# Expert code of a two-layer decoder on TensorE: branches regrouped by parity, and the stream aligned ahead of the seeds

**Profile.** How to read it: one execution, slowest core, us unless ns; L and a number is a source line. 1 busy time by engine, 2 the same in 40 slices (tenths; PEclk the granted TensorE clock), 3 DMA queues, 4 the chain that set the end, 5 groups by cost and what they waited for, 6 DMA issues and landing times.

```text
span 1292.7 us, 17645 instructions
## 1 busy us (share of the span) xinstructions
PE 1094.8 (85%) x6296; PEld 557.6 (43%) x6297; DVE 349.0 (27%) x841; ACT 186.1 (14%) x376; POOL 4.6 (0%) x13
## 2 busy tenths in 40 slices
PE   7999978899977769678899997899999877766685
PEld 5676543344432334233577653444444333332232
DVE  0764650111111111112366453112012111111113
ACT  3233310000010000001323330011001000001000
POOL 0000000000000000000000000000000000000000
PEclk9999998899998889889899998899999988888888
DMA  9914399899999999999931534177999999999995
GB/s 374 390 66 177 130 425 426 365 417 426 427 426 430 427 428 427 428 400 421 419 158 66 194 130 199 74 317 315 426 404 429 428 428 427 428 428 427 428 402 221
DMA packets 37032, 444.65 MB, mean 344 GB/s; under 512 B 4352, under 2 KB 4608, under 8 KB 6144
## 3 DMA queue, kind: packets, MB, share of 16 engines
q1 hardware_dynamic: 35840, 439.91, 81.4%
q0 software_dynamic: 1152, 4.19, 0.8%
HBM read 443.04 MB, written 1.05 MB: 344 GB/s over the span
## 4 chain that ended last, share of the span: by engine, by line
PE 58%; DMA 36%; issue 4%; DVE 2%; ACT 0%; DVEq 0%; SPq 0%
DMA ring<-in_w_down_dram 36%; PE lo L613 13%; PE lo L625 10%; PE acc L524 9%; PE acc L502 5%; PE lo L600 5%; PE lo L732 3%; PE acc L588 3%; PE acc L690 2%; PE lo L588 1%; PE acc L566 1%; PE lo L554 1%; PE acc L486 1%; PE lo L790 1%; PE lo L543 1%
## 5 line engine op out<-in xcount | busy, mean ns | idle before, releaser
L625 PE MATMUL lo<-ring,work 128*32 128x512 f32 x2096 | 265.1, 652 | 135.0 <-DMA ring<-in_w_down_dram 118.4
L613 PE MATMUL lo<-ring,work 128*64 128x512 f32 x800 | 184.2, 617 | 27.8 <-issue 22.8
L625 PEld LDWEIGHTS lo<-ring,work 128*32 128x32 f32 x2096 | 71.2, 116 | 306.5 <-issue 169.8
L600 PEld LDWEIGHTS lo<-work,h 128*128 128x128 f32 x1152 | 144.2, 201 | 71.3 <-issue 65.0
L600 PE MATMUL lo<-work,h 128*128 128x128 f32 x1152 | 162.6, 292 | 3.6 <-DVE work L1357 1.9
L613 PEld LDWEIGHTS lo<-ring,work 128*64 128x64 f32 x800 | 59.4, 142 | 147.5 <-issue 142.9
L524 PE MATMUL acc<-ring 128*128 128x256 f32 x512 | 120.9, 392 | 0.0
L524 PEld LDWEIGHTS acc<-ring 128*128 128x128 f32 x512 | 99.6, 197 | 20.5 <-issue 7.4
L1072 ACT ACTIVATE work<-lo 64x512 f32<-64x512 f32 x24 | 14.2, 593 | 487.6 <-PE lo L625 487.6
L1436 DVE COPY work<-lo 128x512 f32<-128x512 f32 x24 | 16.6, 692 | 219.2 <-PE lo L625 219.2
L690 PE MATMUL acc<-work 64*128 64x512 f32 x264 | 65.6, 615 | 0.0
(11 more groups left out here) (195 smaller groups left out, 712.0 us busy)
## 6 DMA issues: line engine op xcount, KB each, us to landing
ring<-in_w_gate_dram SPq DMA_DIRECT2D x64, 2048.0 KB, 17.8
ring<-in_w_up_dram SPq DMA_DIRECT2D x64, 2048.0 KB, 24.6
ring<-in_w_down_dram SPq DMA_DIRECT2D x48, 2048.0 KB, 23.5
ring<-in_w_in_dram SPq DMA_DIRECT2D x24, 1024.0 KB, 26.1
work<-in_w_down_dram SPq DMA_DIRECT2D x16, 1024.0 KB, 25.5
ln_gb<-in_w_down_dram SPq DMA_DIRECT2D x16, 1024.0 KB, 27.5
ring<-in_w_out_dram SPq DMA_DIRECT2D x8, 1024.0 KB, 28.8
ln_gb<-in_ln_dram POOLq DMA_DIRECT2D x8, 512.0 KB, 11.4
```

Source lines behind the costliest of these rows:

```text
L600: mm = nc.tensor.matmul(lo[:, 2 + k // 4, (k % 4) * P:(k % 4 + 1) * P], h[:, t, k * P:(k + 1) * P], place_t[:, t], start=(k % 4 == 0 and t ...
L613: mm = nc.tensor.matmul(lo[half * W:(half + 1) * W, bank, :], lhsT, slot[:, at:at + 512], start=start, stop=stop, skip_group_check=True)
L625: return nc.tensor.matmul(lo[at * T:(at + 1) * T, bank, :], lhsT, slot[:, col:col + 512], start=start, stop=stop, skip_group_check=True)
```

**Old kernel.**

| | us |
|---|---|
| median of 3 runs | 1293.19 |
| lowest and highest | 1289.43, 1295.51 |
| span of the profiled execution | 1292.7 |
| TensorE busy (PE) | 1094.8 |
| VectorE busy | 349.0 |
| ScalarE busy | 186.1 |
| main DMA queue, share of 16 engines | 81.4% |
| TensorE waiting for w_down loads before L625 | 118.4 |
| TensorE waiting for nothing shown before L613 | 22.8 |

**Computes.**

```python
for l in range(DEPTH):                                   # DEPTH = 2
    y = hybrid_mixer(h, w_in[l], b_forget[l], g_dil[l], g_fox[l], w_out[l])
    h = layer_norm(DEEPNORM_ALPHA * h + y, ln1_g[l], ln1_b[l])
    y = grouped_moe(h, w_router, b_router, w_gate[l], w_up[l], w_down[l])
    h = layer_norm(DEEPNORM_ALPHA * h + y, ln2_g[l], ln2_b[l])

# grouped_moe: softmax of the router's logits, the best of 4 groups by its top two,
# two experts inside it, their gates normalised; then for each expert
a = silu(xblk @ w_gate[e]) * (xblk @ w_up[e])
yb = a @ w_down[e]                                       # added to the tokens by their gates
```

**Patch.** The branches of the item are regrouped: parity is asked first and kind inside it, so that the gate and up products of even experts stand together, then those of odd experts. What follows the gate and up products is chosen by a second set of branches, with the wide item first, then the tiny and the narrow one. A call ahead of the products that seed the accumulators aligns TensorE's stream to a block of 256 instructions. The products and their order within an item are the same.

```diff
@@ -897,6 +897,7 @@
                 logits(0, second_half)
                 pe.wait_ge(actT_act, 8 * l + 8)
                 logits(1, range(KB))
+                pe.addr_align(256, max_nops=0)
                 for t in range(TB):
                     pe.wait_ge(h_ready, 4 * l + 3 + t)
                     seed(t)
@@ -928,29 +929,33 @@
                     odd_up_full = pe.snap(l * (16 * (HALF_TURNS - 1)) + expert * 8 + 8)
                     downs = (odd, full, pe.snap(l * (32 * (HALF_TURNS - 1)) + expert * 16 + 32), odd_full)
                     pe.wait_ge(xg_ready, turn)
-                    with pe.If(kind < TINY_KINDS):
-                        with pe.If(odd < 1):
+                    with pe.If(odd < 1):
+                        with pe.If(kind < TINY_KINDS):
                             tiny_gate_up(EVEN, UP, even_full, even_full)
                         with pe.Else():
-                            tiny_gate_up(ODD, ODD_UP, odd_full, odd_up_full)
-                        tiny_item(downs, g, turn)
-                    with pe.Else():
-                        with pe.If(kind < NARROW_KINDS):
-                            with pe.If(odd < 1):
+                            with pe.If(kind < NARROW_KINDS):
                                 narrow_matrix(0, 0, EVEN, even_full)
                                 narrow_matrix(1, 1, UP, even_full)
                             with pe.Else():
+                                wide_matrix(0, 0, EVEN, even_full)
+                                wide_matrix(1, 2, UP, even_full)
+                    with pe.Else():
+                        with pe.If(kind < TINY_KINDS):
+                            tiny_gate_up(ODD, ODD_UP, odd_full, odd_up_full)
+                        with pe.Else():
+                            with pe.If(kind < NARROW_KINDS):
                                 narrow_matrix(0, 0, ODD, odd_full)
                                 narrow_matrix(1, 1, ODD_UP, odd_up_full)
-                            narrow_item(downs, g, turn)
-                        with pe.Else():
-                            with pe.If(odd < 1):
-                                wide_matrix(0, 0, EVEN, even_full)
-                                wide_matrix(1, 2, UP, even_full)
                             with pe.Else():
                                 wide_matrix(0, 0, ODD, odd_full)
                                 wide_matrix(1, 2, ODD_UP, odd_up_full)
-                            wide_item(downs, g, turn)
+                    with pe.If(kind > NARROW_KINDS - 1):
+                        wide_item(downs, g, turn)
+                    with pe.Else():
+                        with pe.If(kind < TINY_KINDS):
+                            tiny_item(downs, g, turn)
+                        with pe.Else():
+                            narrow_item(downs, g, turn)
                     pe.wait_ge(plan_ready, l + 2)
                     pe.sem_inc(passed, 1)
```

**Effect.** About level: a run takes 0.28% more time than it did.

| | before | after |
|---|---|---|
| median of 11 runs, us | 1292.9 | 1295.57 |
| lowest and highest, us | 1289.0, 1295.7 | 1293.66, 1299.56 |
| span of the profiled execution, us | 1292.7 | 1292.8 |

The ratio after to before is 1.0028, 95% interval 1.0015 to 1.0042: slightly slower, by about 3.6 us by this ratio and by 2.7 us by the medians. The forecast was 7 us off, 1286 us.

A forecast was written before the change was run, and what follows sets the result against it. TensorE was taken to bound each expert stage's start, the weight stream the rest. Up to 15 us in layer 1 and 4 in layer 0 made a 19 us ceiling; about a third, 7 us, gave 1286 us, range 1275 to 1297.

The forecast's parts named there:

- Waits that end by nothing the profile shows: Waits of 7.16 and 3.54 us in layer 1, 6.62 and 6.14 in layer 0, read as first-reached code.
- Layer 1 would spare the wait before its first narrow gates and pay one in the middle: Even gates near the loop head spare 7.16 us; code behind the gates moves far, so a first visit is paid mid-item.
- The 7.16 us: Layer 1, TensorE's wait before the first narrow gate products; the change should spare it.
- The 3.54 us before the first odd item: Layer 1, TensorE's wait before the first odd item; claimed to stay.
- The most that it allowed this layer: Layer 1: waits of 7.1 and 3.5 us, 2.5 us of clock behind the first, about as much behind the second: 15 us.
- Layer 0 could only gain, 4 us at most: Layer 0: transfers lose 0.12 of the 35 us around the second wait, so 4 us at most to win.
- A third of the ceiling is kept: Both layers: of a 19 us ceiling about a third is expected, 7 us off.
- The way to a slower kernel: Two far branches of over 6 us per first item, one more wait in layer 1: 1302 us; slower by over 0.5%: 0.10.

**Why the prediction was wrong.**

The main cause of the outcome: the regrouping spared waits for code at the starts of items and put new ones in their middles, behind the gate products. In layer 0 this cost 8.2 us, in layer 1 it gained 8.0 us, and the kernel came out 0.28% slower instead of 7 us faster. The forecast's range, 1275 to 1297 us, holds the measured 1295.57, but the time moved the other way. With the alignment taken out and the regrouping kept, the kernel took 1297.98 us, ratio 1.0031, so the loss is the regrouping's. With the parity-first grouping kept but the code that follows the gates of a narrow item put directly behind the gates of the odd experts, it took 1281.73 us, ratio 0.9905: the waits of 5.33 us in layer 0 and 5.58 us in layer 1 were gone, and the median lay 13.8 us below the changed kernel's.

**Waits that end by nothing the profile shows are for code that a branch reaches for the first time in a layer: right in the main, too simple in one point.** Of the 16 items of a layer only the first three have them. In the changed kernel the instruction queue brought 10 packets of 16 KB between 150 and 250 us, each of the three long waits has one of them inside it, and none came from 231 us to the end of layer 0's experts. Starting from the kernel with the narrow code behind the odd gates, a block of 254 instructions that never run, set between the two, raised the time by 16.7 us, to 1298.41 us. The simple point: what counts is whether the code has been brought, and not whether it has run. The wide item's code ran for the first time at 911.67 us, in layer 1, after an idle time of 0.62 us and with no packet since 812 us. The Trainium skill, "Runtime: NRT & Kernel Launch", section "Instruction fetch mechanics", says that the code comes in blocks of 16 KiB and that a taken branch to a page outside the current window waits for its fetch; the packet size and the waits agree. The same section calls that window two pages and says there is no cache that profits from locality. For TensorE the trace disagrees: the item code spans 1547 instructions, over six blocks, and after the third item of a layer the items branch about in it without one more packet. It agrees with the 2048 instructions that the section gives as the size of TensorE's instruction memory, into which the item code fits.

**Layer 1 would spare the wait before its first narrow gates and pay one in the middle: right.** The 7.16 us became 0.91, and 5.58 us appeared behind the gates. The 3.54 us before the first odd item went as well, which the prediction did not expect, and with it the slower tiny products, 9.70 to 7.01 us. The most that it allowed this layer was 15 us, and the waits and products spared come to that: 6.25 and 3.54 us of waits, 2.5 and 2.7 us of faster products, 15.0 us. The wait in the middle and the slower gather behind it, 5.58 and 1.4 us, took 7.0 back. The expert stage of layer 1 came out 8.0 us shorter, which is a little more than the whole 7 us forecast.

**Layer 0 could only gain, 4 us at most: this step failed.** The prediction read that transfers lose 4 us there and took that as the bound of what the layer can contribute. It is the bound of a gain; a loss had no bound and no term. It named a far branch in the middle of an item, but put no term for it in layer 0. The first item is tiny and the code behind its gates moved from instruction 376, counted from the products that seed the accumulators, to 1128; it waited 7.84 us there. The second is narrow and waited 5.33 us in its middle. In the kernel before, the first waited there 1.78 us for VectorE and the second not at all. TensorE had no slack in this stretch, since it sets when slots come free: the transfers lost 11.4 us instead of 4.2, and layer 0 ended 8.2 us later. So 8.2 us lost cancel 8.0 us won, in traces of 1292.8 and 1292.7 us; of smaller shifts, 1.9 us were made up between the expert stages and 1.7 us lost again after 888 us. The ratio of 1.0028 has an interval of 1.0015 to 1.0042, and what is left beyond the balance was not located.

**A third of the ceiling is kept: a guess instead of a sum.** The prediction took 7 us of its ceiling of 19. With the narrow code directly behind the odd gates 11.5 us came off, so more was within reach than a third. The part kept back stood for losses that could have been looked for one by one, by walking the first three items of each layer through the new order of the code.

**The alignment was given no term.** On the old order of the code, alone, it took 1285.12 us, ratio 0.9929: it shortened the second wait of each layer, 6.14 to 3.43 us and 3.54 to 1.17 us, and the products behind them ran faster, 13.95 us instead of 15.41 and 7.08 instead of 9.70. On the regrouped code the ratio was 1.0031 without it and 1.0028 with it. With the narrow code directly behind the odd gates the medians were 1281.46 us without it and 1281.73 with it. So what the alignment brings on the old order does not add to the regrouping.

**The way to a slower kernel had the right mechanism in the wrong layer.** The prediction priced one wait more in layer 1, 1302 us. The additional wait came in layer 0, three instead of two, and layer 1 had one instead of two.

Open: why a given first visit waits and another does not. The changed kernel's tiny item had run up to instruction 1337, where the narrow code of the next item begins in the same block, and that item waited 5.33 us all the same. Nine packets came between 179 and 231 us for a loop of seven blocks, so some code was brought more than once. The never-run block moved the wait of layer 0 from one branch to another. The rule by which TensorE keeps or drops code was not settled. Behind the gates of layer 1, which end at 377, the wait was none, 3.25 and 5.58 us with the narrow code at 903, 1157 and 1337. That distance alone makes these waits is argued from this; with it changed the blocks in which the branches on the way lie, and with the never-run block the length of the loop. Shown is that the place of the narrow code decides them.

**What to carry to other kernels.**

When code is moved behind branches in a loop, write down for the first few passes of each outer iteration which parts run, in which order and how far apart they lie, and look for slack at each new branch; here two waits spared in layer 1 and one in layer 0 were paid for by three new ones. Put the code that the first items need, all of it and not its first half alone, close together, and what runs once or never at the end. An alignment is worth measuring by itself, and again after each change of the order: it brought 8 us on one order of the code and nothing that could be measured on two others.

**What the runs showed of the hardware.**

- Code is brought in packets of 16 KB, and how closely they follow each other varies. In the changed kernel they come about 6 us apart in layer 0 (179, 185, 191, 197 us, transfers at 420 GB/s from 176 to 191 us) and about 3 us apart in layer 1 (803, 806, 809, 812 us, transfers at 70 GB/s from 792 to 823 us). That busy transfers slow them is not shown: in the kernel before, two packets of layer 0 come 3 us apart (188, 191 us) beside transfers at 423 to 426 GB/s.
- Once the first items are through, the code that was brought stays for the rest of the expert stage. A loop of 1547 instructions, branched over forward and backward, took no packet between 231 and 620 us, and the wide item's code was there at its first run, at 911.67 us.
- A wait of 6 to 7 us costs more than itself. The narrow gate products behind one take 15.4 to 16.9 us, at granted clocks of 0.83 to 0.91 in the stretches around it, instead of 13.95 at 1.00. The 12 matmuls of the gather take 2.9 us instead of 1.54 behind waits of 5.3 us and more. After a wait of 0.9 or of 3.43 us the gate products take 13.95 us.
- Code that never runs is not free. One block of it, 254 instructions, between the odd gates and the narrow code brought two more packets in layer 0 and one more in layer 1 and cost 16.7 us, 1.3% of the kernel.
